# Weight conversion in pieces of up to 768 columns with four staging buffers, instead of up to 1536 columns with two

**Profile.** How to read it: one execution, slowest core, us unless ns; L and a number is a source line. 1 busy time by engine, 2 the same in 40 slices (tenths; PEclk the granted TensorE clock), 3 DMA queues, 4 the chain that set the end, 5 groups by cost and what they waited for, 6 DMA issues and landing times.

```text
span 5845.0 us, 67710 instructions; the slowest of 8 cores (5829.4 to 5845.0 us)
## 1 busy us (share of the span) xinstructions
PE 3031.5 (52%) x19595; PEld 1530.8 (26%) x19928; DVE 2510.6 (43%) x4051; ACT 1916.3 (33%) x3220; POOL 1402.1 (24%) x1803
## 2 busy tenths in 40 slices
PE   0300456300468788657300578778666310578778
PEld 0300223200233344323200233334322100233333
DVE  5800144467134345244467144344254466144344
ACT  2111332112434444332112344444423122344444
POOL 2000123167101111113267111111122266111111
PEclk9655667655789999767655789999767655789999
DMA  4554300100124333300100123334200100133333
GB/s 110 164 150 144 112 15 10 44 0 0 51 80 119 109 102 120 106 15 10 44 0 0 54 85 118 109 109 122 96 11 8 43 0 0 58 97 113 110 111 119
DMA packets 226264, 419.31 MB, mean 72 GB/s; under 512 B 69488, under 2 KB 147952, under 8 KB 223344
## 3 DMA queue, kind: packets, MB, share of 16 engines
q1 hardware_dynamic: 224656, 409.19, 22.8%
q0 software_dynamic: 1248, 5.77, 0.3%
HBM read 358.26 MB, written 57.15 MB: 71 GB/s over the span
## 4 chain that ended last, share of the span: by engine, by line
PE 38%; POOL 15%; ACT 13%; DVE 13%; DMA 12%; issue 8%; SPq 1%; DVEq 0%; ACTq 0%; POOLq 0%
PE pb L110 38%; POOL big L110 15%; DVE big L110 13%; ACT big L110 12%; DMA big<-w_up 3%; DMA big<-w_in_a 2%; DMA big<-x 2%; DMA big<-w_down 1%; SPq L110 1%; DMA big<-wU_s 1%; DMA big<-wI_s 1%; DMA big<-wD_s 1%; ACT L110 1%; DMA big<-w_out 0%; DMA big<-wO_s 0%
## 5 line engine op out<-in xcount | busy, mean ns | idle before, releaser
L110 PE MATMUL pb<-big 128*128 128x512 bf16 (+5 forms) x19595 | 3031.5, 305 | 2806.2 <-DVE big L110 1494.1
L110 PEld LDWEIGHTS pb<-big 128*128 128x128 bf16 (+2 forms) x19928 | 1530.8, 107 | 4306.4 <-issue 3271.4
L110 POOL TENSOR_TENSOR big<-big 128x512 bf16<-128x512 f32 (+4 forms) x1632 | 1358.3, 842 | 4136.5 <-DVE big L110 1829.8
L110 ACT ACTIVATE big<-big 128x128 bf16<-128x128 f32 (+6 forms) x1059 | 667.6, 643 | 2173.1 <-DVE big L110 902.9
L110 DVE SCALAR_TENSOR_TENSOR big<-pb,big 128x511 f32<-128x511 f32 (+1 forms) x1104 | 809.4, 748 | 700.8 <-PE pb L110 535.5
L110 ACT ACTIVATE big<-pb,big 128x1 f32<-128x1 f32 (+2 forms) x1512 | 785.9, 541 | 731.3 <-POOL big L110 406.5
L110 DVE TENSOR_TENSOR big<-big 128x320 f32<-128x320 f32 (+6 forms) x1335 | 810.7, 628 | 126.2 <-POOL big L110 19.4
L110 DVE TENSOR_TENSOR big<-pb,big 128x512 f32<-128x512 f32 (+2 forms) x640 | 331.2, 528 | 1140.5 <-PE pb L110 1131.8
L110 ACT ACTIVATE big<-pb 128x512 bf16<-128x512 f32 (+2 forms) x444 | 403.9, 934 | 625.2 <-PE pb L110 545.7
L110 DVE RECIPROCAL big<-big 128x1 f32<-128x1 f32 (+2 forms) x194 | 185.2, 955 | 765.0 <-ACT big L110 764.8
L110 DVE COPY big<-pb 64x512 f32<-64x512 f32 (+2 forms) x132 | 80.8, 620 | 340.1 <-PE pb L110 261.4
(11 more groups left out here) (10 smaller groups left out, 9.7 us busy)
## 6 DMA issues: line engine op xcount, KB each, us to landing
big<-wU_s SPq DMA_DIRECT2D x264, 512.0 KB, 3.7
big<-wD_s SPq DMA_DIRECT2D x528, 128.0 KB, 3.3
big<-x SPq DMA_DIRECT2D x96, 512.0 KB, 3.5
y<-big SPq DMA_DIRECT2D x48, 512.0 KB, 2.7
big<-w_up SPq DMA_DIRECT2D x32, 704.0 KB, 5.3
big<-w_in_a SPq DMA_DIRECT2D x16, 768.0 KB, 5.5
big<-wI_s SPq DMA_DIRECT2D x24, 512.0 KB, 3.8
wU_s<-big SPq DMA_DIRECT2D x32, 352.0 KB, 3.4
```

Of the source, the lines that this page charges most:

```text
L110: inst = getattr(eng, meth)(**kwargs)
```

**Old kernel.**

| | us |
|---|---|
| median of 2 runs | 5928.35 |
| the runs | 5853.56, 6003.14 |
| profiled execution, its own time | 5846.56 |
| its span, slowest core | 5845.0 |
| TensorE busy | 3031.5 (52%) |
| VectorE busy | 2510.6 (43%) |
| ScalarE busy | 1916.3 (33%) |
| longest wait of VectorE for ScalarE, before 700 us | 330.6 |

**Reference program.**

```python
h = _rms_norm(x, norm_mix)
proj = h @ w_in                                   # w_in: 1024 x 2560
q, k, v, g, u = jnp.split(proj, [512, 1024, 1536, 2048], axis=-1)
ret = _retention(q, k, v, g, ret_gn_gain)
ssm = _s5(u, ...)
x = x + jnp.concatenate([ret, ssm], axis=-1) @ w_out   # 1024 x 1024
h = _rms_norm(x, norm_ffn)
z = conv3(h @ w_up)                               # w_up: 1024 x 5632
val, gate = jnp.split(z, 2, axis=-1)
x = x + (gelu(gate) * val) @ w_down               # 2816 x 1024
y = _rms_norm(x, norm_final)
```

**Modification.**

`PCH` goes from 1536 to 768 columns and the staging buffers from two to four, so that they take the same room. Each piece now has exactly one store. w_in is cut into 6 pieces for each of 8 row blocks instead of 3 (2 of 768 columns, 4 of 512), w_out into 2 of 512 instead of 1 of 1024, w_up into 8 (6 of 768, 2 of 512) instead of 4 of 1408, and each of the 22 row blocks of w_down into 2 of 512 instead of 1 of 1024. The rest of the kernel stays.

```diff
         nmix = M.alloc(64, F32)
         nffn = M.alloc(64, F32)
-        PCH = 1536
-        wtmp = [M.alloc(PCH * 4, F32) for _ in range(2)]
-        wob = [M.alloc(PCH * 2, BF16) for _ in range(2)]
+        PCH = 768
+        NPS = 4
+        wtmp = [M.alloc(PCH * 4, F32) for _ in range(NPS)]
+        wob = [M.alloc(PCH * 2, BF16) for _ in range(NPS)]
         DMA("ld0", nmix[:, 0:8], nmix_d, (), ["nmix"])
         DMA("ld1", nffn[:, 0:8], nffn_d, (), ["nffn"])
         prep_i = [0]
 
-        def prep(src_, r0, c0, ncols, scale_ap, scale_tok, outs):
-            i = prep_i[0] % 2
+        def prep(src_, r0, c0, ncols, scale_ap, scale_tok, dst_ap, vf, tok):
+            i = prep_i[0] % NPS
             prep_i[0] += 1
             DMA("wpi%d" % i, wtmp[i][:, 0:ncols], src_[r0:r0 + 128, c0:c0 + ncols], (), [("wtmp", i)])
             if scale_ap is None:
                 ACT(wob[i][:, 0:ncols], wtmp[i][:, 0:ncols], AF.Copy, [("wtmp", i)], [("wob", i)])
             else:
                 ACT(wob[i][:, 0:ncols], wtmp[i][:, 0:ncols], AF.Copy, [("wtmp", i), scale_tok], [("wob", i)], scale=scale_ap)
-            for n_, (dst_ap, vf, tok) in enumerate(outs):
-                DMA("wpo%d%s" % (i, "abc"[n_]), dst_ap, vf(wob[i]), [("wob", i)], [tok])
+            DMA("wpo%d" % i, dst_ap, vf(wob[i]), [("wob", i)], [tok])
 
         wI_toks, wO_toks, wU_toks, wD_toks = [], [], [], []
         wI_A = wI[:, 0:16384].rearrange("p (u k c) -> p u k c", u=8, k=8)
         wI_B = wI[:, 16384:20480].rearrange("p (u k c) -> p u k c", u=4, k=8)
         wI_C = wI[:, 20480:28672].rearrange("p (u k c) -> p u k c", u=2, k=8)
         for kt in range(8):
-            prep(w_in_d, kt * 128, 0, 1536, nmix[:, kt:kt + 1], "nmix",
-                 [(wI_A[:, 0:6, kt, :], lambda w: w[:, 0:1536].rearrange("p (u c) -> p u c", u=6), ("wI", kt, 0))])
-            prep(w_in_d, kt * 128, 1536, 1536, nmix[:, kt:kt + 1], "nmix",
-                 [(wI_A[:, 6:8, kt, :], lambda w: w[:, 0:512].rearrange("p (u c) -> p u c", u=2), ("wI", kt, 1)),
-                  (wI_B[:, :, kt, :], lambda w: w[:, 512:1024].rearrange("p (u c) -> p u c", u=4), ("wI", kt, 2)),
-                  (wI_C[:, 0, kt, :], lambda w: w[:, 1024:1536], ("wI", kt, 3))])
-            prep(w_in_d, kt * 128, 3072, 512, nmix[:, kt:kt + 1], "nmix",
-                 [(wI_C[:, 1, kt, :], lambda w: w[:, 0:512], ("wI", kt, 4))])
-            wI_toks += [("wI", kt, n_) for n_ in range(5)]
+            sc_, st_ = nmix[:, kt:kt + 1], "nmix"
+            prep(w_in_d, kt * 128, 0, 768, sc_, st_, wI_A[:, 0:3, kt, :], lambda w: w[:, 0:768].rearrange("p (u c) -> p u c", u=3), ("wI", kt, 0))
+            prep(w_in_d, kt * 128, 768, 768, sc_, st_, wI_A[:, 3:6, kt, :], lambda w: w[:, 0:768].rearrange("p (u c) -> p u c", u=3), ("wI", kt, 1))
+            prep(w_in_d, kt * 128, 1536, 512, sc_, st_, wI_A[:, 6:8, kt, :], lambda w: w[:, 0:512].rearrange("p (u c) -> p u c", u=2), ("wI", kt, 2))
+            prep(w_in_d, kt * 128, 2048, 512, sc_, st_, wI_B[:, :, kt, :], lambda w: w[:, 0:512].rearrange("p (u c) -> p u c", u=4), ("wI", kt, 3))
+            prep(w_in_d, kt * 128, 2560, 512, sc_, st_, wI_C[:, 0, kt, :], lambda w: w[:, 0:512], ("wI", kt, 4))
+            prep(w_in_d, kt * 128, 3072, 512, sc_, st_, wI_C[:, 1, kt, :], lambda w: w[:, 0:512], ("wI", kt, 5))
+            wI_toks += [("wI", kt, n_) for n_ in range(6)]
         for kt in range(8):
-            prep(w_out_d, kt * 128, 0, DM, None, None, [(wO[kt * 128:(kt + 1) * 128, :], lambda w: w[:, 0:DM], ("wO", kt))])
-            wO_toks.append(("wO", kt))
+            for hh in range(2):
+                prep(w_out_d, kt * 128, hh * 512, 512, None, None, wO[kt * 128:(kt + 1) * 128, hh * 512:(hh + 1) * 512], lambda w: w[:, 0:512], ("wO", kt, hh))
+                wO_toks.append(("wO", kt, hh))
         wU_v = wU.rearrange("p (c k v n) -> p c k v n", c=NCT, k=8, v=2)
         for kt in range(8):
             for hf in range(2):
-                for ch_ in range(2):
-                    prep(w_up_d, kt * 128, hf * DFF + ch_ * 1408, 1408, nffn[:, kt:kt + 1], "nffn",
-                         [(wU_v[:, ch_ * 11:(ch_ + 1) * 11, kt, hf, :], lambda w: w[:, 0:1408].rearrange("p (c n) -> p c n", c=11), ("wU", kt, hf, ch_))])
-                    wU_toks.append(("wU", kt, hf, ch_))
+                for (ca, cb_) in ((0, 6), (6, 12), (12, 18), (18, 22)):
+                    nc_ = cb_ - ca
+                    prep(w_up_d, kt * 128, hf * DFF + ca * 128, nc_ * 128, nffn[:, kt:kt + 1], "nffn",
+                         wU_v[:, ca:cb_, kt, hf, :], lambda w, nc_=nc_: w[:, 0:nc_ * 128].rearrange("p (c n) -> p c n", c=nc_), ("wU", kt, hf, ca))
+                    wU_toks.append(("wU", kt, hf, ca))
         for c in range(NCT):
-            prep(w_down_d, c * 128, 0, DM, None, None, [(wD[c * 128:(c + 1) * 128, :], lambda w: w[:, 0:DM], ("wD", c))])
-            wD_toks.append(("wD", c))
+            for hh in range(2):
+                prep(w_down_d, c * 128, hh * 512, 512, None, None, wD[c * 128:(c + 1) * 128, hh * 512:(hh + 1) * 512], lambda w: w[:, 0:512], ("wD", c, hh))
+                wD_toks.append(("wD", c, hh))
```

**Forecast.** The serial weight conversion was taken to bound the change: 108 pieces of 512 columns (454 us) plus 64 of 768 (320 us) make about 774 us instead of 581, +193 us on about 5850, so 6045 us, range 6000 to 6115.

**After the run.** Slower: a run takes 3.8% more time than it did.

The kernel became slower: 6118.36 us (median of 11 runs, 6078.46 to 6241.24) against 5941.26 us before (median of 10, 5853.56 to 6017.02), a ratio of 1.0384 with a 95% interval of 1.0341 to 1.0428. Both medians hold executions that a lower granted clock on one half of the chip made longer, and the ratio leaves those out. The profiled execution took 6078.11 us, its slowest core 6076.6 us, where the one before had 5845.0 us: 231.6 us more.

What follows compares the result with a forecast made beforehand.

Steps and rivals of the forecast that it cites:

- nothing hides the stage: Weight conversion, in series from 35.81 to about 617 us: each microsecond added there is added to the kernel's end.
- four buffers give nothing: SyncE's queue in the conversion: each load stands behind the previous piece's store, so deeper staging gives nothing back.
- the cost goes by the piece: Conversion: each piece costs load, copy and 0.67 us in series; half the bytes cost nearly the same load latency.
- the load term: Load time within each conversion piece's cycle: 2.74 us read for 512 columns, 3.4 us estimated for 768.
- the forecast's base of 5850 us: Whole kernel before the change: undisturbed runs at about 5850 us, the starting point for the predicted time.
- The 2.74 us: Load part of the 4.13 us cycle of a 512-column conversion piece, read from the profile before the change.
- The way to the other side: Conversion: smaller stores let loads land in 2.2 to 2.5 us; stage about 650, kernel about 5920 us; within 2%: 0.06.

**Why the prediction was right in its mechanism and short in its size.**

**The cause.** The forecast held that SyncE's queue, which holds load i, store i, load i+1 in this order, makes each piece wait out its load, its copy and its store's issue, so that more and smaller pieces only add latencies. That is what cost the time. The conversion grew from 584.2 to 823.4 us, +239.1 us, while the rest of the program stayed (5225 and 5217 us). With the stores put three pieces later in the queue, and the same 172 pieces and four buffers, the conversion took 317.3 us. With the stores one piece later, the 86 large pieces in their two buffers took 350.8 us. So in the same room small pieces cost no more than large ones once the queue lets them overlap; in series a piece costs 239.1 / 86 = 2.8 us for each one added.

**That nothing hides the stage** was right. VectorE's longest wait for ScalarE grew from 330.6 to 572.2 us, and the first x load moved from 620.05 to 859.17 us.

**That four buffers give nothing** was right. With two buffers under the small pieces the conversion took 819.9 us, with four 823.4 us. They are worth something only in another queue order: with small pieces and stores one piece late, two buffers took 464.0 us, where four buffers with stores three late took 317.3 us.

**That the cost goes by the piece** was right. Cutting w_down alone into halves moved the first x load by 66.3 us, and within the full change the same part had cost 65.4 us.

**The step that failed is the load term of the sum.** The forecast made the stage 774 us long, +193 us; it became 823.4 us, +239.1 us. The 108 pieces of 512 columns were put at 4.2 us a cycle, which leaves 2.8 us for the load; along core 4's chain of waits their loads took 3.08 us in the mean (2.91 for w_down, 3.09 for w_in, 3.28 for w_out, 3.34 for w_up), which makes 30 us. The 64 pieces of 768 columns were put at 3.4 us of load, 0.9 of copy and 0.67 of the rest; they took 3.63, 0.94 and 0.73 us, 5.3 us a cycle instead of 5.0, which makes 19 us. Together that is the missing 49 us. The growth misses by 46, since the forecast ended the stage before at 617 us and the 584.2 us run to the first x load at 620.05.

**From the stage to the kernel.** By the ratio of 1.0384 (1.0341 to 1.0428) on the forecast's base of 5850 us the kernel grew by 225 us (199 to 250), so 193 lies just below the interval. That gives 6075 us, and 5850 us with the measured stage gives 6089 us, both inside the range of 6000 to 6115. The median of all runs, 6118.36 us, lies 3 us above the range; its counterpart before the change is 5941.26 us, not the base of 5850. So of the 73 us between the forecast of 6045 us and this median the load term explains 46 at most, and the rest is not in the stage: it comes with setting a base of 5850 us against medians over all runs. The range was also narrower than its own bounds: the forecast let a load of 512 columns take 2.6 to 3.2 us and one of 768 columns 2.9 to 4.2 us, and these ends, put into its sum, give 5986 to 6134 us. Both measured means lie inside the bounds.

**Why the load was set too low.** The 2.74 us came from a single load. The eight loads of that size before had a median of 2.88 us and, with two of 4.11 and 5.12 us among them, a mean of 3.29 us. The 108 loads after had a median of 3.00 and a mean of 3.08 us, so most of this gap is in the ordinary load and not in its tail; the 64 of 768 columns had a median of 3.47 us, near the 3.4 of the forecast, and a mean of 3.63, so there it is mostly the tail. In a serial stage the tail is paid in full, so the mean belongs into the sum; but the mean of eight would have been 0.2 us too high. What lengthens the loads is in part the traffic beside them: where each load waited until the store before it had landed, a load of 512 columns took 2.77 us instead of 3.08 and one of 768 columns 3.36 instead of 3.63. Over the pieces that is 34 + 17 = 51 us, about as much as the forecast missed, for its 2.8 and 3.4 us are nearly the lengths of loads without a store beside them. Since its row of 2.74 us had stores beside it all the same, that the two sums come out so alike is partly chance. Which part of the differences between w_out, w_up and w_down comes from the form of the stores, and which from the other work on the chip, was not tried.

**The way to the other side** did not come about. It wanted loads of 512 columns in 2.2 us because the stores beside them are smaller; even with no store beside them they take 2.77 us.

The Trainium skill, page "DMA: Bandwidth & Descriptors", section "Anatomy of one DMA — SWDGE (gpsimd) path", gives a transfer a fixed part of about 2.0 us besides its bytes, which it counts at 436 GB/s. That is a fit for another issuing path, but the trace here agrees in kind: a stage with 86 loads more has 164 us more of load on its chain for the same bytes, 1.9 us for each. By the page's figures a load of 256 KB would take about 2.6 us and one of 384 KB about 2.9 us (estimates); alone they take 2.77 and 3.36 us here, so the part that goes with the bytes is larger in this stage than the page's, and the measured lengths decide.

**What to carry to other kernels.**

Before more staging buffers are made, read the queue that issues both ways: a store that waits for the compute of its own piece, put ahead of the next load, makes any number of buffers work as one. Seen in a profile, this is a row in which the issuing queue waits for the computing engine once per piece, each time for about as long as a load and a copy take (656.1 us in 172 waits, 3.8 us each), with the transfer engines idle half of the time. The count alone does not tell it: with two small pieces under way the queue still waited 162 times, but 1.8 us each. The cure is the order of issues, and only then do buffers pay. In a stage that is serial, fewer and larger pieces are better, and its price is the number of pieces times the mean of the whole cycle, taken from many of them and not from one row.

**What the runs showed of the hardware.**

With up to four small loads and their stores under way, the same bytes moved at 272 GB/s on core 4 instead of 105 (270 to 278 on the eight cores, from 36 to 350 us), in pieces of 256 and 384 KB, though each single w_down load took 4.6 us instead of 2.9. With two under way, larger pieces did better (246 GB/s against 186 for the small ones). In these three kernels the rate goes roughly with the bytes that can be under way and not with the size of the piece; an estimate from the sizes of the w_up and w_in loads is 1.3 MB of loads in four small pieces, 1.4 MB in two large ones and 0.65 MB in two small ones. A load with one store of the piece before beside it, in the serial order, took about 0.3 us longer than one without (3.08 against 2.77 us for 256 KB).
